# Memory attention moved into the preceding output projection, with a wider spacing of the retention loop

**Profile.** The page is one execution under the profiler, slowest core; times in us unless marked ns, Lnnn a source line. Parts: engine busy times, 40 slices in busy tenths (PEclk is TensorE's granted clock), DMA queues, the critical chain, the costliest instruction groups (busy, mean ns, idle before and its releaser), DMA issues.

```text
span 2562.2 us, 49373 instructions; the slowest of 8 cores (2542.4 to 2562.2 us)
## 1 busy us (share of the span) xinstructions
PE 2269.0 (89%) x14896; PEld 1108.3 (43%) x14896; DVE 1284.9 (50%) x3054; ACT 1277.6 (50%) x2657; POOL 471.5 (18%) x844
## 2 busy tenths in 40 slices
PE   2778879789898998999899998989989999998995
PEld 1344344454544444434544445444444344443432
DVE  1255273553636556444745637365464345555444
ACT  3466373563725446353645638254463536446352
POOL 1344242432400123001410024001230000000000
PEclk9899999999999999999999999999999999999998
DMA  8996896876868444764458453684447668474762
GB/s 234 261 275 201 246 182 177 181 176 203 187 201 224 160 145 145 240 181 168 154 184 241 135 202 135 199 227 149 156 144 231 190 202 240 161 238 155 232 179 99
DMA packets 189294, 489.45 MB, mean 191 GB/s; under 512 B 21744, under 2 KB 121328, under 8 KB 163184
## 3 DMA queue, kind: packets, MB, share of 16 engines
q1 hardware_dynamic: 165152, 469.63, 58.8%
q0 software_dynamic: 22160, 15.84, 5.4%
q10 hardware_dynamic: 1728, 0.83, 0.1%
HBM read 436.85 MB, written 80.94 MB: 202 GB/s over the span
## 4 chain that ended last, share of the span: by engine, by line
PE 50%; ACT 13%; DVE 10%; issue 10%; DMA 10%; POOL 3%; SPq 2%; ACTq 1%; DVEq 0%; POOLq 0%
PE psum L809 28%; PE psum L1028 16%; PE psum L913 3%; DMA G<-glu_s 2%; ACT P L1475 2%; DMA convT<-ret_w_in 1%; DMA glu_s<-stage 1%; ACT ON L1461 1%; PE psum L815 1%; POOL small L1599 1%; DMA WS<-wv_s 1%; ACT yT L1386 1%; DMA convT<-ret_w_out 1%; DVE CW L1137 1%; DVE convT L1167 1%
## 5 line engine op out<-in xcount | busy, mean ns | idle before, releaser
L809 PE MATMUL psum<-hT,WS 128*128 128x512 bf16 x4128 | 959.2, 382 | 36.6 <-DVE stage L1130 13.0
L809 PEld LDWEIGHTS psum<-hT,WS 128*128 128x128 bf16 x4128 | 385.9, 98 | 523.6 <-issue 118.0
L1028 PE MATMUL psum<-WS,yT 128*128 128x512 bf16 x2048 | 450.8, 381 | 3.9 <-DVE convT L1167 1.8
L809 PE MATMUL psum<-WS,hT 128*128 128x384 bf16 (+1 forms) x2080 | 429.5, 359 | 21.8 <-DMA WS<-wv_s 13.0
L1533 POOL TENSOR_TENSOR small<-small,mhalf 128x1 f32<-128x1 f32 x132 | 79.2, 600 | 1289.8 <-DVE small L1281 808.0
L1028 PEld LDWEIGHTS psum<-WS,yT 128*128 128x128 bf16 x2048 | 200.5, 98 | 246.3 <-issue 10.3
L1273 DVE TENSOR_TENSOR convT<-psum,gpost 128x512 f32<-128x512 f32 x128 | 88.5, 692 | 425.5 <-ACT junk L1304 425.2
L809 PEld LDWEIGHTS psum<-WS,hT 128*128 128x128 bf16 x2080 | 198.8, 99 | 205.5 <-issue 44.3
L1556 POOL TENSOR_TENSOR QK<-G 128x512 bf16<-128x512 f32 x128 | 162.6, 1270 | 430.7 <-DVE G L1119 429.7
L1386 ACT ACTIVATE yT<-psum 128x512 bf16<-128x512 f32 x256 | 152.3, 595 | 170.4 <-PE psum L809 170.2
L1304 ACT ACTIVATE junk<-psum 128x512 bf16<-128x512 f32 x128 | 76.4, 597 | 290.9 <-PE psum L1028 290.7
(11 more groups left out here) (102 smaller groups left out, 2733.1 us busy)
## 6 DMA issues: line engine op xcount, KB each, us to landing
WS<-wo_s SPq DMA_DIRECT2D x60, 1024.0 KB, 6.0
WS<-wfm_s SPq DMA_DIRECT2D x54, 1024.0 KB, 7.1
G<-glu_s SPq DMA_DIRECT2D x384, 135.0 KB, 5.8
WS<-wug_s SPq DMA_DIRECT2D x48, 1024.0 KB, 5.9
X<-x SPq DMA_DIRECT2D x64, 512.0 KB, 7.9
X<-xm_s SPq DMA_DIRECT2D x64, 512.0 KB, 7.0
WS<-wqk_s SPq DMA_DIRECT2D x28, 1024.0 KB, 6.8
WS<-wv_s SPq DMA_DIRECT2D x28, 768.0 KB, 5.5
```

The lines of the kernel that those rows point to most:

```text
L809: ins = t.matmul(out, lhsT=l, rhs=r, start=(i == 0), stop=(i == len(pairs) - 1))
L1028: ins = t.matmul(bank(b), lhsT=yT[:, OUT_ROWS[8 * h + i], h_cols(c)], rhs=w_tile(w)[:, i, :], start=(h == 0 and i == 0), stop=(h == 1 and ...
```

**Timings so far.**

| | before |
|---|---|
| median of three runs | 2576.44 us |
| the profiled execution's own time | 2563.75 us |
| its span on the slowest core | 2562.2 us |
| spans of the 8 cores | 2542.4 to 2562.2 us |
| TensorE matmul busy | 2269.0 us (89%) |
| VectorE busy | 1284.9 us (50%) |
| ScalarE busy | 1277.6 us (50%) |
| GpSimd busy | 471.5 us (18%) |
| mean granted TensorE clock | 0.979 |
| mean DMA rate | 191 GB/s |

**Task.**

```python
D_MODEL, BATCH, SEQ, DEPTH, MEM_LEN = 1024, 16, 2048, 2, 256
# MIX_WIDTH 2048, 4 memory heads of 128, 8 retention heads (qk 128, v 192), CHUNK 128, CONV_WIDTH 31
...
def chunkwise_retention(q, k, v):
...
    def step(state, qkv):
        qn, kn, vn = qkv
        scores = jnp.einsum('bihd,bjhd->bhij', qn, kn) * intra[None]
        inner = jnp.einsum('bhij,bjhv->bihv', scores, vn)
        cross = jnp.einsum('bihd,bhdv->bihv', qn, state) * xi[None, :, :, None]
        new_state = state * chunk_decay[None, :, None, None] + jnp.einsum(
            'bjhd,bjhv->bhdv', kn * zeta[None, :, :, None], vn)
        return new_state, inner + cross
...
def memory_attention(xq, mem_k, mem_v):
...
    scores = jnp.einsum('bshd,bmhd->bhsm', q, mem_k).astype(jnp.float32) * (XATTN_HEAD_DIM ** -0.5)
    p = jax.nn.softmax(scores, axis=-1).astype(mem_v.dtype)
    o = jnp.einsum('bhsm,bmhd->bshd', p, mem_v)
...
    for i in range(DEPTH):
        h = rmsnorm(x, norm_pre_g[i])
        if i % N_MIXERS == 0:
            branch, xq, gate = retention_branch(h @ ret_w_in[j], positions)
        else:
            branch, xq, gate = conv_branch(h @ conv_w_in[j], ...)
        xa = memory_attention(xq, mem_k, mem_v)
        y = jnp.concatenate([branch, xa], axis=-1) * jax.nn.silu(gate)
        x = x + rmsnorm(y @ w_out, norm_post_g[i])
```

**Modification.** From the second section on, the features that the memory attention needs are computed after the first quarter of the preceding section's output projection, and the scores, exponentials, scaling and transposition follow between the 12 parts that remain (`memory_out`), for both layers; only the first section keeps them in its loop. The squares and the gain of the projection's result (`out_scale`) are issued chunk by chunk. In the retention loop, keys are transposed two steps ahead, the outputs alternate between banks 5 and 3, the copy of the state is a step of its own before the normalisation, and the transposition of the previous chunk comes at the end of the step, in a tile bank. Tiles in the head of a section rotate over four banks. At the very end, three blocks of the last residual rows are loaded before the projection, whose second column half goes chunk by chunk with the result's last arithmetic.

```diff
     for j in range(LN_INSIDE, 14):
         e.ln_block(k, j)
-    for nb in range(2):
-        e.out_half(L, k, nb, 0)
-        e.out_half(L, k, nb, 1)
-        e.out_scale(L, k, nb)
+    for c in range(3):
+        e.residual_load(L, k, c)
+    out_half(e, L, k, 0, 0)
+    out_half(e, L, k, 0, 1)
+    e.out_begin(L, k, 1, 0)
+    e.out_begin(L, k, 1, 1)
     for c in range(NCH):
-        e.residual_load(L, k, c)
+        e.out_part(L, k, 1, 0, c)
+        e.out_part(L, k, 1, 1, c)
+        e.out_scale(L, k, 1, c)
         e.residual(L, k, c)
+        if c == 0:
+            e.residual_load(L, k, 3)
     e.end()
 
 
@@ -159,8 +165,8 @@
             tile(i)
             if i == 0:
                 e.ret_out(r)
-                e.ret_turn(r - 1)
             if i == 2:
+                e.ret_state(r)
                 e.ret_norm(r)
             if i == 4:
                 e.ret_turn(r)
@@ -172,7 +178,17 @@
                 e.ln_block(k, LN_INSIDE + i)
 
 
-def out_proj(e, before, tile):
+def out_half(e, L, k, nb, h, between=None):
+    e.out_begin(L, k, nb, h)
+    for c in range(NCH):
+        e.out_part(L, k, nb, h, c)
+        if between is not None:
+            between(c)
+        elif h:
+            e.out_scale(L, k, nb, c)
+
+
+def out_proj(e, before, tile, group=None):
 
...
@@ -186,17 +202,44 @@
     e.residual_load(L, k, 0)
     e.residual_load(L, k, 1)
     e.residual_load(L, k, 2)
-    e.out_half(L, k, 0, 0)
+    out_half(e, L, k, 0, 0)
+    if group is not None:
+        for i in range(4):
+            tile(i)
+        memory_out(e, before, group)
+        return
     if L == 1:
         tile(0)
         tile(1)
-    e.out_half(L, k, 0, 1)
-    e.out_scale(L, k, 0)
+    out_half(e, L, k, 0, 1)
     for i in range(2 * L, 4):
         tile(i)
-    e.out_half(L, k, 1, 0)
-    e.out_half(L, k, 1, 1)
-    e.out_scale(L, k, 1)
+    out_half(e, L, k, 1, 0)
+    out_half(e, L, k, 1, 1)
+
+
+def memory_out(e, before, group):
+
+    scores = {0: 0, 1: 1, 3: 2, 4: 3, 5: 4, 6: 5, 7: 6, 8: 7}
+    scales = {2: 0, 5: 1, 7: 2, 9: 3}
+    turns = {4: 0, 7: 1, 9: 2, 11: 3}
+    for q in range(3):
+        nb, h = (q + 1) // 2, (q + 1) % 2
+
+        def between(c):
+            part = 4 * q + c
+            if part in scores:
+                e.mem_scores(*group, scores[part])
+            if h:
+                e.out_scale(*before, nb, c)
+            if part in scores:
+                e.mem_exp(*group, scores[part])
+            if part in scales:
+                e.mem_scale(*group, scales[part])
+            if part in turns:
+                e.mem_turn(*group, turns[part])
+
+        out_half(e, *before, nb, h, between)
 
...
     head_tiles(e, before, first, 16)
     e.ret_keys(16 * k)
-    out_proj(e, before, lambda j: e.feature(0, k, j))
+    e.ret_keys(16 * k + 1)
+    out_proj(e, before, lambda j: e.feature(0, k, j), (0, k) if k else None)
     gates = iter(range(4, 20))
+    loads, rows = ((3, 6, 8, 10), (5, 8, 11, 13)) if k else ((8, 9, 10, 11), (10, 11, 12, 13))
+    loads, rows = [{s: c for c, s in enumerate(at)} if after is not None else {} for at in (loads, rows)]
 
...
-        if s < 15:
-            e.ret_keys(r + 1)
-        if 4 <= s < 12:
+        if k == 0 and 4 <= s < 12:
             e.mem_scores(0, k, s - 4)
-        if after is not None and 8 <= s < 12:
-            e.norm_load(after[0], after[1], s - 8)
+        if s in loads:
+            e.norm_load(after[0], after[1], loads[s])
         if before is not None and s < 4:
             if s == 1:
                 e.residual_load(before[0], before[1], 3)
@@ -241,17 +285,19 @@
                 e.value(k, hp + 1, 2 * c - 4)
         else:
             gate()
+        if k == 0 and 4 <= s < 12:
+            e.mem_exp(0, k, s - 4)
         if s < 15:
             e.ret_out(r)
-            if s:
-                e.ret_turn(r - 1)
             e.ret_scores(r + 1)
-        if 4 <= s < 12:
-            e.mem_exp(0, k, s - 4)
-            if s % 2:
-                e.mem_scale(0, k, (s - 4) // 2)
-        if after is not None and 10 <= s < 14:
-            e.norm_square(after[0], after[1], s - 10)
+        if s < 14:
+            e.ret_keys(r + 2)
+        if s < 15:
+            e.ret_state(r)
+        if k == 0 and 4 <= s < 12 and s % 2:
+            e.mem_scale(0, k, (s - 4) // 2)
+        if s in rows:
+            e.norm_square(after[0], after[1], rows[s])
         if hp in (1, 2):
             if k:
                 e.value(k, hp + 1, c)
@@ -263,10 +309,12 @@
             gate()
         if s < 15:
             e.ret_norm(r)
-        if 4 < s < 13 and s % 2 == 0:
+        if s:
+            e.ret_turn(r - 1)
+        if k == 0 and 4 < s < 13 and s % 2 == 0:
             e.mem_turn(0, k, (s - 6) // 2)
-        if after is not None and 10 <= s < 14:
-            e.norm_row(after[0], after[1], s - 10)
+        if s in rows:
+            e.norm_row(after[0], after[1], rows[s])
         if s == 1:
             gate()
         if s == 15:
@@ -275,8 +323,8 @@
             e.rope_angle(after[1], s - 11)
         if after is not None and after[0] == 0 and s == 14:
             e.rope(after[1])
-        if after is not None and 11 <= s < 15:
-            e.norm_turn(after[0], after[1], s - 11)
+        if s - 1 in rows:
+            e.norm_turn(after[0], after[1], rows[s - 1])
 
 
 def section1(e, k, before, after):
...
 
-    out_proj(e, before, second)
+    out_proj(e, before, second, (1, k))
     gates = iter(range(4, 20))
 
 
     for cb in range(12):
-        if 1 <= cb < 4:
-            e.mem_scores(1, k, 2 * cb)
-            e.mem_exp(1, k, 2 * cb)
         if cb:
             e.conv_cast(k, cb - 1)
         if cb == 0 and before is not None:
...
+        def out_bank(r):
+            return 5 if r % 2 else 3
+
...
                     turn[0] += 1
-                    return (0, 1, 2, 7)[turn[0] % (4 if in_loop[0] else 3)]
+                    return (0, 1, 2, 7)[turn[0] % (4 if four[0] else 3)]
...
@@ -862,6 +900,7 @@
                         if c == 0:
                             wait_w(t, w)
                         if hp == 0:
+                            four[0] = k > 0
                             t.wait_ge(*empty(("tr", 0, k, c)))
...
                         if cb == 0:
+                            four[0] = True
                             for c in range(NCH):
...
                             t.wait_ge(*empty(("fm", L, k, 3)))
-                        b = 6 + p if L == 1 else tile_bank()
+                        b = tile_bank()
 
                     def ret_scores(self, r):
-                        in_loop[0] = r % 16 < 15
+                        if r % 16 == 0:
+                            four[0] = True
+                            turn[0] = 3
                         t.wait_ge(*empty(("rk", r)))
...
                     def ret_turn(self, r):
                         t.wait_ge(*empty(("o", r)))
-                        fill(("tn", r), 3)
-                        turned(3, ON[r % 2], 3).then_inc(s_full[3], 1)
-
-                    def out_half(self, L, k, nb, h):
+                        b = tile_bank()
+                        fill(("tn", r), b)
+                        turned(b, ON[r % 2], 3).then_inc(s_full[b], 1)
+
+                    def out_begin(self, L, k, nb, h):
                         w = ("out", L, k, nb, h)
+                        if nb == 0 and h == 0:
+                            four[0] = False
                         wait_w(t, w)
                         if nb == 0 and h == 0:
                             for hd in range(4):
...
                                      bias=lnb[:, cb:cb + 1]).then_inc(s_act, 1)
                         N.up("act", (k, cb))
 
-                    def ret_norm(self, r):
+                    def ret_state(self, r):
                         hp = r % 16 // 4
                         a.wait_ge(*empty(("d", r)))
                         a.wait_ge(*full(("o", r)))
                         a.activation(out=state_bf[:, 2 * hp:2 * hp + 2, :], in_=state[:, 2 * hp:2 * hp + 2, :], func=AF.Copy
                                      ).then_inc(s_stbf, 1)
                         N.up("stbf", r)
+
+                    def ret_norm(self, r):
+                        b = out_bank(r)
                         a.wait_ge(s_rs, N.at("rs", r))
                         if r >= 2:
                             a.wait_ge(*full(("tn", r - 2)))
                         for h in range(2):
-                            ins = a.activation(out=ON[r % 2][:, h * DV:(h + 1) * DV], in_=bank(5)[:, h * DV:(h + 1) * DV],
+                            ins = a.activation(out=ON[r % 2][:, h * DV:(h + 1) * DV], in_=bank(b)[:, h * DV:(h + 1) * DV],
                                                func=AF.Identity, scale=r_rs[r % 2][:, h:h + 1], bias=r_nb[r % 2][:, h:h + 1])
-                        ins.then_inc(s_free[5], 1)
+                        ins.then_inc(s_free[b], 1)
```

(64 more changed lines are left out.)

**Outcome.** Run time went down by 3.1%.

The change makes the kernel faster by 3.1%: the ratio of its time to the time before is 0.9689, with a 95% interval from 0.9654 to 0.9723. Four of its six runs took 2489.99 to 2498.91 us; the other two, at 2635.54 and 2703.27 us, had one die at a lower granted clock, and such runs are left out of every ratio here.

A forecast was written before the change was run, and what follows sets the result against it. TensorE, busy 89% of the span, was taken to set the pace, so only its idle time and the end could shrink. Gains of 60 + 8 + 16 = 84 us, less 4, took 2576 to 2496 us, range 2466 to 2534.

The forecast's parts named there:

- 60 for the waits in the loop: Retention loop: three quarters of TensorE's 81.6 us of waits (44.0 copied keys and queries, 37.6 output bank) go, 60 us.
- 8 for the attention's: Memory attention: of the 15.2 us that its scores waited for exponentials, 8 us are gained.
- 4 of new ones: Projection: 4 us of new waits, where scores and turns rotate over three banks.
- where it had 16: Kernel's end: three residual-row loads, 12.7 us, with issues and stores about 16 us, go when loaded ahead.
- what the removed waits would uncover: Retention loop: mask and state on VectorE, shared tile banks and the first section's attention wait next; hence 60 of 81.6 us.
- a busy ScalarE: Retention loop: waits for keys and output last because ScalarE is busy, 9.62 of 10 us in a late piece.
- the estimated six: Projection: moved exponentials, squares and copies raise ScalarE from 1.91 and VectorE from 0.69 to about 6 of ten us.
- The way to a slower kernel: Projection: 0.6 us stalls in each of 12 later parts in 15 sections, 108 us more, ending near 2604 us.

**Why the prediction was right, and where its reasons were not.**

The main cause of the 3.1% is that TensorE hardly waits any more in the retention loop, and this took two parts of the change at once: the wider spacing of the loop, in it the second output bank above all, and the departure of layer 0's memory attention from it. With the old loop put back alone the kernel took 0.9893 of the time before, with layer 0's attention put back in the loop alone 0.9867, with both put back 0.9909, and with neither 0.9689. In one late loop TensorE idled 11.5 us before and 2.4 us after. The new end, with the residual rows loaded ahead, gives about 0.6% of the 3.1%.

- **The time.** Forecast were 2496 us; the runs behind the ratio took 2490.0 to 2498.9, and 0.9689 of 2576 is 2496 us. In the profiled executions the span shrank by 72.1 us: 46.6 us of idle time ahead of the last matmul, where the prediction had 64 (60 for the waits in the loop and 8 for the attention's, less 4 of new ones); 18.4 us behind it, where it had 16; and 7.1 us of matmul time, for which it had no term. That the total came so near is partly luck, as its terms are off in ways that cancel.
- **The waits in the loop.** The prediction counted on 60 us, three quarters of the 81.6 us that TensorE waited there for copied keys and for the output bank. In the trace after, 81.1 us of them are gone. What limits the gain is not what remains of them but what other waits took back: the total idle time fell by 65.0 us, 18.4 of them at the end.
- **Which waits come in their place.** This step failed. The prediction named the mask and the state on VectorE and the tile banks as what the removed waits would uncover. Those came to 3.8 us for the mask, 3.5 us for the copied state (which ScalarE writes) and, for the copied values that hold a tile bank, 5.8 us more. Larger were two transfers: 18.8 us more for the convolution's rows and 12.1 us more for the value weights. The convolution writes its gated rows to memory and reads them back, and with the attention's matmuls gone from between there was less work to hide that trip: with layer 1's attention put back into the convolution alone, the wait fell from 36.1 to 15.5 us. That run took 0.9702 (0.9643 to 0.9760) of the time before, so the move of layer 1's attention brought nothing that could be measured. The longer wait for value weights goes with the new loop and not with the attention: it was 25.1 us with all of the change and 22.2 us with layer 0's attention back in the loop, but 9.7 us with the old loop and 8.9 us with both put back, against 13.0 us before. The page "DMA: Bandwidth & Descriptors" of the Trainium skill (Anatomy of one DMA) puts most of a transfer's fixed cost into the confirmation that its last byte has landed, for transfers issued by GpSimd. The gated rows are issued by SyncE, in 135 KB each, with a median of 5.9 us from issue to landing, and no run here splits that time.
- **Where in the span.** The prediction put one share on all eight loops together and set only the first one apart. The four sections of layer 0 before the first convolution gained 12.7 us together, though 45.2 us of waits for keys and output bank had stood in their part of the trace (between 100 and 720 us); between the first and the last convolution, with four more loops, 42.0 us were gained. The wait for value weights lies in this first part almost wholly: 23.3 of its 25.1 us. There the DMA engines are busy 0.9 of the time or more in five of the twelve slices of 62 us after the change, and in three of twelve before; that the load on them is the reason was not tested.
- **Why the waits lasted.** The prediction blamed a busy ScalarE, by a stretch of the loop in which it was busy 9.62 us of ten. That step failed. With the old loop and the attention moved, ScalarE was busy 63% of a late loop, against 73% before, and TensorE waited 92.5 us over the span for the same two things, against 81.6; with all of the change, a stretch has ScalarE at 9.00 of ten and TensorE at 9.29. With the old loop and the attention moved, ScalarE was itself idle 36 times, 30.4 us together, until GpSimd had the factors of the normalisation. So what counts is the time through the chain of short operations on VectorE, GpSimd and ScalarE before the one bank is free, and not ScalarE's load alone. With a single output bank in the changed kernel the wait for that bank alone was 69.7 us and the ratio 0.9851. The page "Perfetto Trace Analysis" of the Trainium skill (Identifying Performance Opportunities) says that the same gap repeated on the engine that should be saturated can mean too few buffers for the next tile; by that rule, the trace with one bank agrees, with 65 such waits.
- **The parts as separate terms.** The prediction gave the spacing 60 us and the attention's move 8 us, as if each had its own worth. The 8 us stood for 15.2 us that the attention's scores had waited for exponentials; 10.2 us of them went, and the 5.0 us left are all in the first section, which keeps its attention in the loop. By the ratios the spacing alone brought 0.4% and layer 0's move alone 0.2%, neither clear of zero, and both together 2.2%: with one done, other waits stay or come in its place. In the new loop with the attention still in it, TensorE waited 35.0 us for copied values to release a tile bank, against 10.4 with all of the change. Whether that comes from the number of banks or from the order of ScalarE's work was not told apart.
- **The projection.** Forecast were 4 us of new waits in the projections, where the moved attention has three banks. They were 12.2 us, and all in the first projection: 5.9 us for a bank of the projection to be scaled, 4.7 us for the first copied query features and 1.6 us for scaled probabilities. In a later projection TensorE waited for nothing and was busy 19.87 of 20 us, with ScalarE at 6.03 and 7.99 of ten and VectorE at 5.63 and 7.06, somewhat more than the estimated six. The way to a slower kernel, a stall of 0.6 us in each of the later parts of every projection, did not come about.
- **The end.** Forecast were 16 us. The stretch behind the last matmul shrank from 25.4 to 7.0 us, 18.4 us. With the old end put back alone it was 27.5 us, 14.9 of them three loads of residual rows one after the other, and the ratio 0.9746.

**What to carry to other kernels.**

Where a loop holds several short dependent chains, the parts of a loosening are not to be costed one by one: the longest chain left may set the step, as it did here, so ask for each part what waits next if it alone is done. A wait for an engine is no sign that the engine is overloaded; look at the buffer that the wait would release, and count how many of its kind a step uses. And before work is taken out of a stage, see which transfer that work was hiding.

**What the runs showed of the hardware.**

- With the same 489.45 MB moved, at a mean of 197 instead of 191 GB/s, some transfers landed later: the median from issue to landing rose from 6.8 to 8.3 us for the 1024 KB blocks of query and key weights and from 5.5 to 7.2 us for the value weights. Others of the same size did not: it stayed at 7.1 us for the feature weights and went from 5.9 to 5.8 us for those of the convolution's input. So the mean rate alone does not tell the time of a transfer; what does was not tested.
- The granted TensorE clock was slightly lower after the change: 0.976 and 0.975 as the medians of the two dies, against 0.980 and 0.981 before, in kernels with the same matmuls. It was 0.974 with the new loop and the attention in it, and 0.979 and 0.980 with the old loop and the attention moved. With the new loop and one output bank it was 0.979 and 0.977. What that costs was not measured by itself.
